# Expert weights read two blocks at a time into a ring of six slots

### Which function is being tuned?

```python
def expert_block(args):
    xb, e = args
    gu = xb @ w_gate_up[e] + b_gate_up[e]          # (rows, 1024) @ (1024, 2048)
    gate = jnp.minimum(gu[:, :D_FF], SWIGLU_LIMIT)
    up = jnp.clip(gu[:, D_FF:], -SWIGLU_LIMIT, SWIGLU_LIMIT)
    act = (up + 1.0) * gate * jax.nn.sigmoid(SWIGLU_ALPHA * gate)
    return act @ w_down[e] + b_down[e]             # (rows, 1024) @ (1024, 1024)
...
out = jnp.zeros((n_tok, D), h.dtype).at[row_tok].add(ys * row_w[:, None])
```

### What was edited?

Two blocks that follow each other are read by one transfer into two neighbouring slots of the ring. There are three semaphores for the six slots, one for each pair; the sync engine waits until the low parts of both old blocks of the pair are made; the high part of either block waits for the pair's transfer. Ring, buffers and arithmetic stay.

```diff
-        ring_in = [sem(f"ring_in{s}") for s in range(RING)]
+        ring_in = [sem(f"ring_in{s}") for s in range(RING // 2)]
...
             def load_gu(e, slot, k):
-                sp.dma_start(RINGB[:, slot, :], gu_v[bass.ds(e, 1), k].rearrange("a p n -> (a p) n")
-                             ).then_inc(ring_in[slot], 16)
+                sp.dma_start(RINGB[:, slot:slot + 2, :], gu_v[bass.ds(e, 1), k:k + 2].rearrange("a k p n -> (a p) k n")
+                             ).then_inc(ring_in[slot // 2], 16)
 
             def load_dn(e, slot, q):
-                sp.dma_start(RINGB[:, slot, :].rearrange("p (r n) -> p r n", r=2),
-                             down_v[bass.ds(e, 1), q].rearrange("a p r n -> (a p) r n")).then_inc(ring_in[slot], 16)
+                sp.dma_start(RINGB[:, slot:slot + 2, :].rearrange("p q (r n) -> p q r n", r=2),
+                             down_v[bass.ds(e, 1), q:q + 2].rearrange("a q p r n -> (a p) q r n")
+                             ).then_inc(ring_in[slot // 2], 16)
...
-                    for k in range(RING):
+                    for k in range(0, RING, 2):
                         load_gu(0, k, k)
...
-            for k in range(RING, GU):
-                sp.wait_ge(lo_done, k - RING + 1)
+            for k in range(RING, GU, 2):
+                sp.wait_ge(lo_done, k - RING + 2)
                 load_gu(0, k % RING, k)
...
-                for k in range(CHUNKS):
-
-                    sp.wait_ge(lo_done, i * CHUNKS + (GU + k - RING + 1))
+                for k in range(0, CHUNKS, 2):
+
+                    sp.wait_ge(lo_done, i * CHUNKS + (GU + k - RING + 2))
                     if k < GU:
                         load_gu(en, (GU + k) % RING, k)
                     else:
                         load_dn(e, (GU + k) % RING, k - GU)
...
-            for q in range(DN):
-                sp.wait_ge(lo_done, i * CHUNKS + (GU + q - RING + 1))
+            for q in range(0, DN, 2):
+                sp.wait_ge(lo_done, i * CHUNKS + (GU + q - RING + 2))
                 load_dn(e, (GU + q) % RING, q)
...
-                act.wait_ge(ring_in[slot], i * 32 + 16 * (s // RING + 1))
+                act.wait_ge(ring_in[slot // 2], i * 32 + 16 * (s // RING + 1))
```

### What does the profiler show before the change?

The page is one execution under the profiler, slowest core; times in us unless marked ns, Lnnn a source line. Parts: engine busy times, 40 slices in busy tenths (PEclk is TensorE's granted clock), DMA queues, the critical chain, the costliest instruction groups (busy, mean ns, idle before and its releaser), DMA issues.

```text
span 1751.5 us, 20017 instructions
## 1 busy us (share of the span) xinstructions
PE 1545.3 (88%) x6670; PEld 1198.1 (68%) x6670; DVE 1407.5 (80%) x1051; ACT 988.4 (56%) x777; POOL 655.5 (37%) x311
## 2 busy tenths in 40 slices
PE   2499878679638999999999999999999999999981
PEld 1345544344437888888888888888888888888861
DVE  3412556666557999999999999999999999999983
ACT  1032221230026777777777777777777777777751
POOL 1000000010022455545554455545554455545552
PEclk7599888889759999999999999999999999999996
DMA  8901222422428899999999999999999999999963
GB/s 220 328 7 48 96 96 96 147 62 101 168 107 298 331 378 365 361 376 384 363 376 372 386 386 368 360 374 381 366 369 362 386 377 366 363 379 380 372 230 120
DMA packets 117766, 499.44 MB, mean 285 GB/s; under 512 B 12350, under 2 KB 31978, under 8 KB 83888
## 3 DMA queue, kind: packets, MB, share of 16 engines
q1 hardware_dynamic: 105772, 468.41, 68.7%
q0 software_dynamic: 10304, 28.33, 6.7%
q10 hardware_dynamic: 1668, 2.43, 1.0%
HBM read 481.82 MB, written 26.48 MB: 290 GB/s over the span
## 4 chain that ended last, share of the span: by engine, by line
PE 83%; DVE 8%; DMA 3%; ACT 2%; issue 2%; POOL 1%; POOLq 0%; SPq 0%; DVEq 0%; ACTq 0%
PE PS L677 41%; PE PS L689 20%; PE PS L481 4%; PE PS L635 3%; PE PS L487 2%; DMA MB<-in_w_mod 2%; PE PS L534 2%; PE PS L668 2%; PE PS L696 2%; PE PS L710 2%; DVE GT L980 1%; PE PS L576 1%; PE PS L546 1%; PE PS L703 1%; DVE WL L1233 1%
## 5 line engine op out<-in xcount | busy, mean ns | idle before, releaser
L1233 DVE TENSOR_TENSOR WL<-RINGB,WH 128x2048 fp32r<-128x2048 f32 x396 | 995.4, 2551 | 56.8 <-ACT WH L886 52.4
L886 ACT ACTIVATE WH<-RINGB 128x2048 fp32r<-128x2048 f32 x396 | 756.0, 1918 | 308.3 <-PE PS L677 208.9
L677 PE MATMUL PS<-WH,XH 128*128 128x512 f32 x1056 | 416.1, 394 | 7.9 <-DVE XL L1252 7.9
L677 PE MATMUL PS<-WL,XH 128*128 128x512 f32 x1056 | 413.1, 391 | 0.0
L677 PE MATMUL PS<-WH,XL 128*128 128x512 f32 x1056 | 412.4, 391 | 0.0
L1390 POOL TENSOR_TENSOR UC<-UC,GC 128x1024 f32<-128x1024 f32 x33 | 144.5, 4379 | 473.3 <-DVE UC L1242 473.3
L677 PEld LDWEIGHTS PS<-WH,XH 128*128 128x128 f32 x1056 | 199.4, 189 | 48.9 <-issue 5.8
L677 PEld LDWEIGHTS PS<-WL,XH 128*128 128x128 f32 x1056 | 199.2, 189 | 42.3
L677 PEld LDWEIGHTS PS<-WH,XL 128*128 128x128 f32 x1056 | 199.4, 189 | 40.7
L689 PE MATMUL PS<-WH,AH 128*128 128x512 f32 x528 | 209.3, 396 | 5.9 <-DVE AL L1247 5.9
L689 PE MATMUL PS<-WH,AL 128*128 128x512 f32 x528 | 206.5, 391 | 0.0
(11 more groups left out here) (247 smaller groups left out, 1559.6 us busy)
## 6 DMA issues: line engine op xcount, KB each, us to landing
RINGB<-in_w_gate_up SPq DMA_DIRECT2D x264, 1024.0 KB, 9.4
RINGB<-in_w_down SPq DMA_DIRECT2D x132, 1024.0 KB, 9.9
MB<-in_w_mod SPq DMA_DIRECT2D x16, 1024.0 KB, 5.2
WIN<-in_w_in SPq DMA_DIRECT2D x3, 3072.0 KB, 28.2
MB<-in_w_mod SPq DMA_DIRECT2D x4, 2048.0 KB, 21.5
WOUT<-in_w_out SPq DMA_DIRECT2D x1, 4096.0 KB, 12.4
acc<-ZERO POOLq DMA_DIRECT2D x1, 2560.0 KB, 18.2
band_dram<-BANDS ACTq DMA_DIRECT2D x1, 2304.0 KB
```

Source lines behind the costliest of these rows:

```text
L677: mm = pe.matmul(PS[:, 2 + g, :], xs[:, k, :], ws[:, b, g * 512:(g + 1) * 512], start=(k == 0 and n == 0), stop=False, skip_group_check=True)
L886: act.activation(WH[:, b, :], RINGB[:, slot, :], ACT.Copy).then_inc(hi_done, 1)
L1233: v.tensor_tensor(WL[:, b, :], RINGB[:, slot, :], WH[:, b, :].bitcast(F32), ALU.subtract).then_inc(lo_done, 1)
```

### How fast was the old version?

| | before |
|---|---|
| median of 3 runs | 1754.85 us (1752.81 to 1754.91) |
| profiled execution | 1753.17 us, span 1751.5 us |
| PE busy | 1545.3 us (88%) |
| DVE busy | 1407.5 us (80%) |
| ACT busy | 988.4 us (56%) |
| high part WH, L886, ACT | x396, mean 1918 ns; idle before 308.3 us, 208.9 of it until PE L677 |
| low part WL, L1233, DVE | x396, mean 2551 ns; idle before 56.8 us, 52.4 of it until ACT L886 |
| gate_up blocks, 264 issues | 1024.0 KB each, median 9.4 us from issue to landing |
| down blocks, 132 issues | 1024.0 KB each, median 9.9 us from issue to landing |
| w_mod blocks, early in the kernel, 16 issues | 1024.0 KB each, median 5.2 us |

### What happened to the run time?

The edit cost 7.3% of the run time.

The changed kernel takes 1881.52 us (median of 4 runs, 1878.81 to 1885.46) against 1753.96 us for the kernel before in the same rounds: ratio 1.0729, 95% interval 1.0708 to 1.0750. That is 127.6 us more, or 3.9 us for each of the 33 tiles. The forecast was 1755.5 us, range 1751 to 1775.

What follows compares the result with a forecast made beforehand. The prediction took TensorE to bound the expert loop, with nothing to gain. Lateness of 0.5 us against a 3.2 us reserve made 33 tiles x 0, and 1755 us; predicted 1755.5 us, range 1751 to 1775.

Steps and rivals of the forecast that it cites:

- TensorE bounds the kernel before: In the expert loop TensorE was taken as busy for all of every 100 us, one tile taking 35.82 us; no gain possible.
- the window of the load: For gate_up blocks 6 and 7, time from pair issue at 1228.85 to block 6's due time at 1237.81: 9.0 us.
- the tightest pair: Claimed to be gate_up blocks 6 and 7, with 9.0 us left and a landing estimated at 7.7 us from a short queue.
- The 9.5 us used for a loaded queue: Time a block takes in the loaded queue, set against the 9.0 us left for gate_up blocks 6 and 7.
- the reserve of 3.2 us ahead of TensorE: ScalarE works three blocks ahead of TensorE, about 7.8 us; less 1.92 and 2.65 us for the two parts, 3.2 us.
- 0.5 us of lateness: How late gate_up blocks 6 and 7 would be if landing took the loaded queue's 9.5 us.
- The road to slower: Later pair issue idles queues, data late every tile, VectorE recovers about 1 us; further 1 us lost: 1788 us; slower 0.30.
- the forecast sum: Loss over the expert loop's tiles: 33 tiles x 0, giving 1755 us.

### Why was the prediction wrong?

The main cause. Reading the weights in pairs delays the down blocks twice: the first block of a pair is asked for one low part later, and it may not be used until its neighbour has landed too. They feed a closed loop (down blocks land, ScalarE makes the high part, VectorE works down its list, the next down blocks are issued) that had about 1 us of slack in a tile of 35.82 us. With both delays made in transfers of 1 MB, and nothing else, the kernel took 1874.96 us against 1753.19, a loss of 121.8 us; the whole change lost 127.6 us. With both delays on the down blocks alone it lost 86.7 us.

The sum as it should have been made. The second down pair is issued one low part later, 2.28 us, and lands in 12.9 us where its first block landed in 10.4, 2.5 us more. Of these 4.8 us the slack takes 1.1, and 3.7 us are left; times 33 tiles that is 122 us, against 127.6 measured. It is worked out after the fact from one tile of each trace. By the medians of 17 tiles the first block landed in 10.7 us before and the pair in 13.3 after, and the slack was 0.8: 2.28 and 2.6 less 0.8 is 4.1 us a tile, where the tile grew from 35.8 to 39.8.

Point by point:

- That TensorE bounds the kernel before and that nothing could be gained fits the runs: it was busy for the whole of 100 us at a granted clock of 1.00, the 2.4 GHz level, and the change saved nothing.
- The first step that failed was the window of the load. The prediction took the eight low parts as evenly spaced at 2.65 us and gave the pair of gate_up blocks 6 and 7 9.0 us from issue to need. The first two took 3.37 and 4.49 us, beside GpSimd's products, so the second ended at 1231.3 and not 1228.85; the window is 1237.81 less 1231.3, 6.5 us. An even share of a group is not the time of its first members. This error did not set the loss: VectorE waited 0.80 us for that pair and then 3.76 us for the first down pair all the same.
- The second was the choice of the tightest pair. That early pair lands where the queues are short, in 7.4 us in the kernel after. The down pairs land where the gather and the indirect add of results share the queues, and take 12.9 us. Without those two transfers they took 9.6 us, and the pairs cost 33.8 us in place of 127.6. The 9.5 us used for a loaded queue was a median over gate_up blocks of 1 MB, and it was set for a pair of 2 MB; the single down blocks had 10.0 us in the trace from 1000 to 1500 us, and 10.4 for the one that counted.
- The step that decided was the reserve of 3.2 us ahead of TensorE, set against 0.5 us of lateness to make a loss of 0. The distance between ScalarE and TensorE lies behind VectorE, which is 97% busy and in the same loop: whatever arrives late pushes its whole list, and with it the next issue. The slack of the loop was 1.1 us in one tile, 0.8 in the median, and not 3.2. The same mistake was made again for the kernel in which every block of 1 MB was issued as early as before but used only when its neighbour had landed: it was expected at no more than 1770 us and took 1806.34.
- The road to slower was named rightly (idle queues, data late in every tile, VectorE unable to make up more than about 1 us), but only as a rival, and its further loss was put at 1 us a tile, 1788 us in all; it was 3.9 us a tile. The delays behind it, 2.28 and 2.5 us, were what the forecast sum put at 0 for every tile.

What the indirect transfers do is less to make a pair later than to use up the slack. Without them block 2 of down lay ready for 4.3 us in the kernel before (median of 17 tiles) against 0.8 with them, while in the changed kernel its pair still took 2.9 us longer to land than the single block, 10.1 us against 7.2. By these medians 2.28 and 2.9 less 4.3 is 0.9 us a tile, and 33.8 us over 33 tiles is 1.0.

The two delays do not simply add. With the first block issued later and nothing else the kernel lost 44.1 us, with joint use and nothing else 53.2, with both 121.8, 24.5 more than their sum. That fits slack that each alone has to use up first (0.8 us times 33 is 26 us), but no run changed the slack and nothing else.

The size of the transfer is at most a small part of the cause: with everything but the size the ratio was 1.0696 (1.0675 to 1.0716), with it 1.0729 (1.0708 to 1.0750), 6 us more, which these runs barely tell apart from none. Nor was there anything to win by it. The Trainium skill's page "DMA: Bandwidth & Descriptors", in its rules for kernel authors, gives 1 MiB and more for each DMA over 128 partitions as the way to full bandwidth. The blocks before had that size already, and the traces agree that it was enough: from 1000 to 1500 us the kernel before reached 430 GB/s in its best slices of 12.5 us and the changed one 422.

### What carries over to other kernels?

In a ring of fixed memory, larger transfers are paid in look-ahead: six slots in three pairs issue the first block of a pair one block later and let it be used only with the second. Before merging transfers, follow the tightest block around the whole loop, from its landing through the engines to the low part that frees its slot and to the next issue, with the duration of each instruction at its place and not the mean of its group; the slack is the time from landing to use, in many tiles and not in one. Here it was about 1 us with an engine in the loop 97% busy, and the buffers further down did not replace it. Look first at the transfers that land beside other traffic: here they were the ones that came late.

### What did the runs show of the hardware that was not expected?

- A weight transfer's landing time here depended on its place in the tile more than on its size: a 2 MB pair took 7.4 us ahead of the indirect transfers and 12.9 us beside them, while two medians for the same place were 10.7 us for 1 MB and 13.3 us for 2 MB. One gather and one add of 0.5 MB each a tile made 3.3 us of the down pair's landing (12.9 against 9.6 us). The other 2.2 us of the difference by place remained without them, and no run tells what made them.
- VectorE's subtraction of 128 by 2048 elements took 2.28 us, but 3.37 and 4.49 us where it started while one of GpSimd's products of 4.3 us was running, the latter ending about one undisturbed duration after GpSimd's end. What counted was which started first: in all 33 tiles a subtraction that began 0.17 us ahead of the first product overlapped it and still took 2.28 us. The Trainium skill's page "SBUF — State Buffer", section "Who interferes with whom", says that a VectorE instruction with two inputs in SBUF contends with a GpSimd instruction that reads SBUF. The trace agrees, with 4.49 against 2.28 us: this subtraction reads both of its inputs from SBUF.
